# F32 downs and row-wise values with fixed tokens on both halves of the array, a last norm on 128 partitions, and weight blocks issued without a limit

### Which function is being tuned?

```python
def reference(...):                       # SEQ = 512, D_MODEL = 1024, D_FF = 2816, CONV_WIDTH = 3, all f32
    h = x @ w_in + b_in                   # stick-breaking and forgetting q, k, v, forget logits, two gates
    ...                                   # two attention branches, 8 heads each, gated and merged, times w_out
    x = layer_norm(DEEPNORM_ALPHA * x + mix, ln1_g, ln1_b)
    u_gate, u_val = split(x @ w_up)       # 2816 channels each
    a = gelu(causal_depthwise_conv(u_gate, w_conv, b_conv)) * u_val
    ffn = a @ w_down
    x = layer_norm(DEEPNORM_ALPHA * x + ffn, ln2_g, ln2_b)
```

### What was edited?

- Weights and activations of the downs stay f32; no high and low parts are written. For each down the 64 tokens are fixed and the two halves of 512 output channels move, one on each 64-column half of the array, into partitions 0 to 63 and 64 to 127 of one bank.
- The values of the first 16 channel blocks come from 16 blocks of rows of `w_up` (128 rows x 1024 channels): tokens fixed, weights moving, on both halves; ScalarE copies each group of eight, and TensorE turns it back with 16 transposes in all. The last six channel blocks keep the old form.
- Downs come eight or more channel blocks behind their gate, two for each of the last six.
- The last norm works on 128 partitions x 512 channels; two small products bring the statistics of the halves together.
- The stream loses its limit of four blocks under way, and the ring has 37 slots, not 33.

```diff
 MAIN = SEQ // N_CORES
 HALO = CONV_WIDTH - 1
 NQ = HALO + MAIN
-LAG = 4
-A_SLOTS = 7
-LAG_END = 4
+A_SLOTS = 10
+G_SLOTS = 10
+GROUP = 8
+N_ROWS = 2 * GROUP
+DOWNS = {f: [f - GROUP] for f in range(GROUP, 2 * GROUP)}
+DOWNS.update({16: [8, 9], 17: [10, 11], 18: [12, 13], 19: [14, 15], 20: [16, 17], 21: [18, 19]})
+ACTIVATES = {f: [f - GROUP] for f in range(GROUP, 2 * GROUP)}
+ACTIVATES.update({16: [8, 9, 10, 11], 17: [12, 13, 14, 15], 18: [16, 17], 19: [18], 20: [19], 21: [20, 21]})
...
-FFN, STREAM = [], []
+FFN = []
 for _f in range(FB):
-    FFN += [("gate", _f), ("val", _f)] + ([("down", _f - LAG)] if _f >= LAG else [])
-    STREAM += [("gate", _f), ("val", _f)] + ([("down", _f - LAG + 1)] if _f >= LAG - 1 else [])
-FFN += [("down", _f) for _f in range(FB - LAG, FB)]
-STREAM += [("down", _f) for _f in range(FB - LAG + 1, FB)]
-N_UP = {block: N_FFN + i for i, block in enumerate(STREAM)}
-N_BLOCKS = N_FFN + len(STREAM)
+    FFN += [("gate", _f), ("rows" if _f < N_ROWS else "val", _f)] + [("down", _d) for _d in DOWNS.get(_f, ())]
+FFN += [("down", FB - 2), ("down", FB - 1)]
+N_UP = {block: N_FFN + i for i, block in enumerate(FFN)}
+N_BLOCKS = N_FFN + len(FFN)
 RING = 23
-IN_FLIGHT = 4
-X_SLOTS, H_SLOTS = 8, 2
+X_SLOTS, H_SLOTS = 12, 2
 SLOTS = RING + X_SLOTS + H_SLOTS
...
     x_at = top
     ring_x = at("ring_x", [P, X_SLOTS, 1024], f32, x_at)
-    ring_x_lo = at("ring_x_lo", [P, X_SLOTS, 1024], f32r, x_at)
+    w_hi = new("w_hi", [P, HI_SLOTS, 1024], f32r)
...
                     used(sp, n_key(UNITS - 1))
-                if n >= RING:
-
-                    arrived(sp, n - IN_FLIGHT)
...
-                        sp.dma_start(ln_rows[0:MAIN, r, :], rows[1 + r, :].partition_broadcast(MAIN)).then_inc(row_in, 16)
-            for h in range(2):
-                cs = slice(512 * h, 512 * (h + 1))
-                sp.wait_ge(y_done, h + 1)
-                sp.dma_start(out[:, cs], y[0:MAIN, cs]).then_inc(stored, 16)
+                        for e in range(2):
+                            sp.dma_start(ln_rows[rows_of(e), r, :],
+                                         rows[1 + r, 512 * e:512 * (e + 1)].partition_broadcast(MAIN)).then_inc(row_in, 16)
+            sp.wait_ge(y_done, 1)
+            for e in range(2):
+                sp.dma_start(out[:, 512 * e:512 * (e + 1)], y[rows_of(e), :]).then_inc(stored, 16)
             sp.wait_ge(stored, 2 * 16)
 
...
-                nc.scalar.activation(gelu[:, f % 2, :], conv[:, f % 2, :], ACT.Gelu).then_inc(gelu_done, 1)
-                if f >= LAG - 1:
-                    high(N_UP["down", f - LAG + 1])
-            for f in range(FB - LAG + 1, FB):
-                high(N_UP["down", f])
+                if f >= G_SLOTS:
+
+                    act.wait_ge(act_ready, f - G_SLOTS + 1)
+                nc.scalar.activation(gelu[:, f % G_SLOTS, :], conv[:, f % 2, :], ACT.Gelu).then_inc(gelu_done, 1)
+                if f in (GROUP - 1, N_ROWS - 1):
+
+                    used(act, N_UP["rows", f])
+                    if f > GROUP:
+                        act.wait_ge(rows_turned[0], 1)
+                        act.wait_ge(rows_turned[1], 1)
+                    nc.scalar.activation(row_values[:], bank(ROWS_BANK + f // GROUP), ACT.Copy).then_inc(rows_out, 1)
             table(SET_LN_EXP)
...
 
-
-            for h in range(2):
-                if h == 0:
-                    act.wait_ge(down_half, 1)
-                else:
-                    used(act, N_BLOCKS - 1)
-                cs = slice(512 * h, 512 * (h + 1))
-                nc.scalar.activation(y_low[0:MAIN, cs], bank(DOWN_BANK + h)[MAIN:2 * MAIN, :], ACT.Copy).then_inc(low_done, 1)
-            act.wait_ge(y_aggred, 1)
-            nc.scalar.activation(s_log[0:MAIN], bn_mv[0:MAIN, 1:2], ACT.Ln, bias=ln_eps[0:MAIN]).then_inc(s_logged, 1)
+            act.wait_ge(s_summed, 1)
+            nc.scalar.activation(s_log[:], s_whole[:], ACT.Ln, bias=ln_eps[:]).then_inc(s_logged, 1)
             act.wait_ge(s_logged, 1)
-            nc.scalar.activation(s_r0[0:MAIN], s_log[0:MAIN], ACT.Exp, scale=-0.5).then_inc(s_rooted, 1)
-            nc.scalar.activation(s_var[0:MAIN], bn_mv[0:MAIN, 1:2], ACT.Identity, bias=eps_half[0:MAIN],
-                                 scale=-0.5).then_inc(s_vared, 1)
+            nc.scalar.activation(s_r0[:], s_log[:], ACT.Exp, scale=-0.5).then_inc(s_rooted, 1)
 
...
-            def down_low(f):
-
-                n = N_UP["down", f]
-                dve.wait_ge(hi_ready, SPLIT_INDEX[n] + 1)
-                nc.vector.tensor_tensor(low(n), raw(n), plain(high_of(n)),
...
-                                        ALU.subtract).then_inc(down_lo_ready, 1)
+            for e in range(2):
+                cs, others = rows_of(e), rows_of(1 - e)
+                nc.vector.tensor_scalar(half_sum[:, cs], ident[:, cs], 0.5, None, ALU.mult)
+                nc.vector.tensor_copy(half_diff[:, cs], ident[:, others]).then_inc(halves_set, 1)
 
             def activate(f):
 
-                j = f % 2
                 dve.wait_ge(gelu_done, f + 1)
-                used(dve, N_UP["val", f])
-                nc.vector.tensor_tensor(a_raw[:, j, :], bank(VAL_BANK + j)[:, 0:MAIN], gelu[:, j, :],
-                                        ALU.mult).then_inc(act_ready, 1)
-                dve.wait_ge(act_ready, f + 1)
+                if f < N_ROWS:
+                    dve.wait_ge(rows_turned[f % GROUP // 4], f // GROUP + 1)
+                    values = turned_place(f)
+                else:
+                    used(dve, N_UP["val", f])
+                    values = bank(VAL_BANKS[f - N_ROWS])[:, 0:MAIN]
                 if f >= A_SLOTS:
 
                     used(dve, N_UP["down", f - A_SLOTS])
-                part = a_parts[:, f % A_SLOTS, :]
-                nc.vector.tensor_copy(part[:, 0:MAIN], a_raw[:, j, :]).then_inc(a_high, 1)
-                dve.wait_ge(a_high, f + 1)
-                nc.vector.tensor_tensor(part[:, MAIN:2 * MAIN], a_raw[:, j, :], plain(part[:, 0:MAIN]),
-                                        ALU.subtract).then_inc(a_split, 1)
+                nc.vector.tensor_tensor(a[:, f % A_SLOTS, :], values, gelu[:, f % G_SLOTS, :], ALU.mult).then_inc(act_ready, 1)
 
             for f in range(FB):
...
                     nc.vector.scalar_tensor_tensor(conv[:, j, :], bank(GATE_BANK + j)[:, tap:tap + MAIN], col[:, c:c + 1],
                                                    conv[:, j, :], ALU.mult, ALU.add).then_inc(after, 1)
-                if f > 0:
-                    activate(f - 1)
-                if f >= LAG - 1 and f - LAG + 1 not in POOL_DOWNS:
-                    down_low(f - LAG + 1)
-            activate(FB - 1)
-            for f in range(FB - LAG + 1, FB):
-                if f not in POOL_DOWNS:
-                    down_low(f)
-
-            m = slice(0, MAIN)
-            for h in range(2):
-                cs = slice(512 * h, 512 * (h + 1))
-                dve.wait_ge(low_done, h + 1)
-                nc.vector.tensor_tensor(y[m, cs], bank(DOWN_BANK + h)[m, :], y_low[m, cs], ALU.add).then_inc(y_added, 1)
-                dve.wait_ge(y_added, h + 1)
-                nc.vector.bn_stats(bn_parts[m, h, :], y[m, cs]).then_inc(y_stated, 1)
-            dve.wait_ge(y_stated, 2)
-            nc.vector.bn_aggr(bn_mv[m, :], bn_parts[m].rearrange("p a b -> p (a b)")).then_inc(y_aggred, 1)
-            dve.wait_ge(y_aggred, 1)
-            dve.wait_ge(row_in, 2 * 16)
-            nc.vector.scalar_tensor_tensor(y[m, :], y[m, :], bn_mv[m, 0:1], ln_rows[m, 0, :], ALU.subtract,
+                for d in ACTIVATES.get(f, ()):
+                    activate(d)
+                if f == 1:
+
+                    dve.wait_ge(halves_set, 2)
+                    nc.vector.scalar_tensor_tensor(half_diff[:], half_diff[:], -0.5, half_sum[:], ALU.mult,
+                                                   ALU.add).then_inc(halves_set, 1)
+                    dve.wait_ge(halves_set, 3)
+                    nc.vector.scalar_tensor_tensor(half_sum[:], half_sum[:], 2.0, half_diff[:], ALU.mult,
+                                                   ALU.subtract).then_inc(halves_set, 1)
+
+            used(dve, N_UP["down", FB - 1])
+            nc.vector.bn_stats(bn_parts[:], bank(DOWN_BANK)).then_inc(y_stated, 1)
+            dve.wait_ge(y_stated, 1)
+            nc.vector.bn_aggr(bn_mv[:], bn_parts[:]).then_inc(y_aggred, 1)
+            dve.wait_ge(y_met, 1)
+            nc.vector.tensor_copy(y_mv[:, 0:3], bank(STAT_BANK)[:, 0:3]).then_inc(y_merged, 1)
+            dve.wait_ge(y_merged, 1)
+            nc.vector.scalar_tensor_tensor(s_whole[:], y_mv[:, 2:3], y_mv[:, 2:3], y_mv[:, 1:2], ALU.mult,
+                                           ALU.add).then_inc(s_summed, 1)
+            dve.wait_ge(row_in, 4 * 16)
+            nc.vector.scalar_tensor_tensor(y[:], bank(DOWN_BANK), y_mv[:, 0:1], ln_rows[:, 0, :], ALU.subtract,
                                            ALU.mult).then_inc(y_gained, 1)
```

(143 more changed lines are left out.)

23 lines of the change are left out of this document (4 added, 19 removed).

### Where does the old version spend its time?

One profiled execution on the slowest core, in us unless ns is written; L12 is line 12 of the kernel. 1 busy time (PEld: TensorE's weight loads), 2 busy tenths in 40 slices (PEclk: granted clock), 3 DMA queues, 4 the chain that ended last, 5 costly groups with the idle time before them and its releaser, 6 DMA issues.

```text
span 269.0 us, 7596 instructions; the slowest of 8 cores (261.9 to 269.0 us)
## 1 busy us (share of the span) xinstructions
PE 242.7 (90%) x3224; PEld 189.3 (70%) x3225; DVE 174.0 (65%) x366; ACT 111.3 (41%) x173; POOL 46.1 (17%) x23
## 2 busy tenths in 40 slices
PE   8899999998999999999998799894999969999650
PEld 3788888886777888887787633394977758888430
DVE  1429911678879889887688820753466763776675
ACT  3456212133672475455247600222244442454731
POOL 0659914500024007002000000000000000000600
PEclk9999999999999999999999889998899998999997
DMA  5999999999997666958497999999999999995001
GB/s 130 295 354 310 327 342 316 296 330 277 306 294 219 222 211 193 257 205 244 169 282 211 301 291 304 293 304 309 309 311 310 290 325 321 319 294 199 0 2 40
DMA packets 20169, 69.35 MB, mean 258 GB/s; under 512 B 2273, under 2 KB 2529, under 8 KB 20135
## 3 DMA queue, kind: packets, MB, share of 16 engines
q1 hardware_dynamic: 20135, 68.86, 82.4%
HBM read 68.58 MB, written 0.26 MB: 256 GB/s over the span
## 4 chain that ended last, share of the span: by engine, by line
PE 77%; DVE 12%; issue 5%; ACT 3%; DMA 2%; SPq 0%; DVEq 0%; ACTq 0%
PE ps L867 74%; DMA ring<-w_stream_in 2%; PE ps L1009 2%; DVE sb_t L719 1%; DVE ring_lo L803 1%; DVE a_parts L818 1%; DVE k_parts L686 1%; DVE r_parts L774 1%; DVE bn_parts L845 1%; DVE k_sums L630 1%; DVE y L843 0%; DVE r_rows L771 0%; DVE sb_t L722 0%; DVE sb_z L697 0%; DVE f_low L622 0%
## 5 line engine op out<-in xcount | busy, mean ns | idle before, releaser
L430 POOL TENSOR_TENSOR ring_lo<-ring,w_hi 128x1024 fp32r<-128x1024 f32 x17 | 42.1, 2492 | 206.3 <-ACT w_hi L449 198.9
L867 PEld LDWEIGHTS ps<-x1T,ring 128*64 128x64 f32 x960 | 30.9, 139 | 11.2 <-issue 11.2
L867 PE MATMUL ps<-x1T,ring 128*64 128x66 f32 (+1 forms) x960 | 33.1, 226 | 6.3 <-issue 6.2
L449 ACT ACTIVATE w_hi<-ring 128x1024 fp32r<-128x1024 f32 x24 | 25.0, 1051 | 21.5 <-PE ps L867 15.3
L867 PE MATMUL ps<-x_hi,w_hi 128*128 128x512 f32 x72 | 29.0, 403 | 0.0
L867 PE MATMUL ps<-x_lo,w_hi 128*128 128x512 f32 x72 | 28.2, 391 | 0.0
L867 PE MATMUL ps<-own,ring 128*64 128x66 f32 x768 | 25.6, 222 | 0.0
L867 PEld LDWEIGHTS ps<-own,ring 128*64 128x64 f32 x768 | 23.9, 137 | 1.7 <-issue 1.6
L583 DVE TENSOR_TENSOR x_lo<-x_raw,x_hi 128x512 fp32r<-128x512 f32 x8 | 16.3, 2061 | 13.5 <-ACT x_hi L454 13.4
L867 PE MATMUL ps<-x_hi,ring_lo 128*128 128x512 f32 x64 | 24.9, 389 | 0.0
L828 DVE SCALAR_TENSOR_TENSOR conv<-ps,col,conv 128x64 f32<-128x64 f32 x44 | 12.5, 284 | 18.9 <-ACT conv L548 17.7
(11 more groups left out here) (129 smaller groups left out, 397.8 us busy)
## 6 DMA issues: line engine op xcount, KB each, us to landing
ring<-w_stream_in SPq DMA_DIRECT2D x102, 512.0 KB, 7.2
ring_x<-w_stream_in SPq DMA_DIRECT2D x16, 512.0 KB, 6.8
x_raw<-xT_in SPq DMA_DIRECT2D x8, 256.0 KB, 10.5
ring_h<-w_stream_in SPq DMA_DIRECT2D x4, 512.0 KB, 6.4
ring<-w_stream_in SPq DMA_DIRECT2D x2, 256.0 KB, 4.3
vb_row<-rows_in SPq DMA_DIRECT2D x1, 512.0 KB, 9.6
ln_rows<-rows_in SPq DMA_DIRECT2D x2, 256.0 KB, 8.3
own<-x_own_in SPq DMA_DIRECT2D x1, 264.0 KB, 14.6
```

What stands on the lines that cost most here:

```text
L430: nc.gpsimd.tensor_tensor(low(n), raw(n), plain(high_of(n)), ALU.subtract).then_inc(lo_ready, 1)
L449: nc.scalar.activation(high_of(n), raw(n), ACT.Copy).then_inc(hi_ready, 1)
L867: return nc.tensor.matmul(out_, lhs, rhs, start=start, stop=stop, skip_group_check=True)
```

### How fast was the old version?

| | us |
|---|---|
| time, median of 3 | 271.39 |
| time of the profiled execution | 270.85 |
| its span, slowest core | 269.0 |
| spans of the eight cores | 261.9 to 269.0 |
| TensorE busy, of the span | 242.7 (90%) |
| VectorE busy | 174.0 |
| ScalarE busy | 111.3 |
| weights and inputs moved per core | 69.35 MB, mean 258 GB/s |

### What was predicted before the run?

The saturated weight stream was to bound the kernel, with TensorE's shortened work meeting it: last product at about 248 us, 7 us behind it, a span of 255 us, plus 1.9 us between span and time: 257 us, range 253 to 262.

### What happened to the run time?

New time over old: 0.9476, so faster.

The changed kernel takes 256.87 us (median of 4 runs, 255.97 to 257.83) where the kernel before took 271.02 us beside it: ratio 0.9476, 95% interval 0.9438 to 0.9514. The forecast was 257 us. On a second chip the same kernel took 255.70 us against 270.80 us, ratio 0.9446 (0.9402 to 0.9491). All times measured here are medians of the executions in which the cores of neither die fell behind at a lower granted clock; the 267.66 us that some forecasts quote for the kernel without row-wise values is a median with two slower executions in it.

What follows compares the result with a forecast made beforehand.

Steps and rivals of the forecast that it cites:

- The halves overlap: Downs and row blocks: f32 products of 512 columns run two at a time on the array halves, 0.9 us for both.
- the strongest rival: Downs and row blocks take 1.8 us without overlap; TensorE needs 34 us more, time about 290 us; chance of slower 0.04.
- A down: 1.65 to 0.9 us, 16 us in all: Channel mixing: four split products, about 1.65 us a down, become 0.9 us for both halves; 16 us less over 22.
- TensorE's work: 72 us and a few stalls, to 247 or 250 us: Channel mixing: from 174.5 us TensorE has some 72 us of work and a few stalls, ending at 247 or 250 us.
- waits for splits: Channel mixing before the change: TensorE is late, 13 us between last weights and last product, and waits for splits.
- The row form: 4 us less for the products, 2 us more for turning them: Values in channel mixing: 16 row blocks take 0.9 instead of about 1.15 us, 4 us less; turning costs about 2 us.
- The stream doesn't get faster: Weight stream in channel mixing: stays at about 310 GB/s until about 246 us, limited by rate, not four blocks under way.
- TensorE meets the stream: End of channel mixing: TensorE's work ends with the weight stream, the last product at about 248 us.
- From where the chain leaves TensorE to the end: 9.4 to 7 us: Behind the last product: copy, adds, a statistics pass and half a scaling go, about 3.3 us; meeting of halves adds 1.

### Why was the prediction right, and where it was not?

**The time.** 257 us was forecast and 256.87 measured. The mechanism that was named, less TensorE work in the downs, is one of two main causes; the other was not foreseen, and several terms were wrong with errors that made up for each other. That the number came out so close is in part luck.

**The main cause.** The channel mixing on TensorE, from its first product to its last, took 69.4 us in the mean of the eight cores instead of 81.9. Two reasons share this: f32 downs need less of TensorE than split ones, and TensorE waits less for its own instructions, which are fetched by DMA beside the weight stream. Four kernels between the two tell them apart (means of the eight cores, us; the last column is idle time without a semaphore behind it):

| kernel | stretch | busy | idle | of it, no semaphore |
|---|---|---|---|---|
| before | 81.9 | 73.8 | 8.1 | 4.7 |
| before, without the limit on weight blocks under way | 87.0 | 74.8 | 12.2 | 8.7 |
| f32 downs, new norm, 37 slots, all values from column blocks, with the limit | 76.2 | 65.6 | 10.5 | 9.5 |
| the same without the limit | 80.6 | 66.2 | 14.4 | 13.9 |
| changed kernel, limit put back | 70.6 | 64.6 | 6.0 | 0.5 |
| changed kernel | 69.4 | 64.0 | 5.4 | 0.8 |

The f32 downs (with the norm and the four more slots, which no run tried apart) take about 8 us of busy time and give 2 back in stops: 6 us of the stretch. The row-wise values, with the later downs that go with them, take about 5.5 us more with the limit and 11 without it: four fifths of that is idle time, and the rest is busy time of cores that were granted less than 1.00. By the times the kernel with f32 downs and no row-wise values, without the limit, stood at 266.4 us, only 1.1% below the kernel before.

The stops last up to 2.9 us and come after each 250 or so records of products and weight loads. With the same instructions and most of the weight stream left out they vanished, and the kernel took 247.56 us. In the traces every stop of 0.8 us or more between 178 and 244 us (20 before, 62 with f32 downs and column values without the limit) ends 1.0 to 1.8 us behind the landing of a 16,384-byte transfer of kind "instruction"; for example one landed at 199.58 us and TensorE, which stopped at 199.71, went on at 201.13. So the row form helps because a column block takes 64 products and weight loads and a row block 8, and the channel mixing 2,160 records instead of 3,021. That the transfers come late because weights are queued ahead of them is inferred: a trace has their start and not the time at which they were asked for. What speaks for it is that the stops are shorter with fewer weights queued (7.1 to 11.5 us by core instead of 10.9 to 16.3) and all but gone with a light stream (0 to 1.1 us). The Trainium skill ("Runtime: NRT & Kernel Launch", section "Instruction fetch mechanics") says that an engine's instructions are refilled in blocks of 256 over a DMA queue of its own, and that crossing a block is mostly hidden. The queue and the spacing here agree; hidden it is not, at 11 to 16 us in the kernel with f32 downs and column values.

**The halves overlap.** The forecast inferred from the 64-column products that two f32 products on the two halves of the array run at once also with 512 columns, and named the opposite as the strongest rival, with 290 us. Right: 88 records of 0.6 us were busy for 22.6 us in all, and from the start of a down to the next block it is 0.86 us.

**A down: 1.65 to 0.9 us, 16 us in all.** The new cost was right (0.86 us), the old one wrong. It was taken as four times the mean length of a record, 0.39 to 0.47 us, but these records start 0.23 to 0.34 us apart and overlap: from the start of a split down to the start of the next block the kernel before took 1.13 us. The downs gave 0.27 us each, 6 us in all. Gate and value of a channel block, whose column form the forecast priced the same before and after, went from 2.02 to 1.87 us together, 3 us more in all. At a granted clock of 1.00 TensorE's busy time fell by 8 to 9 us (72.1 to 72.9 before, 63.7 to 64.4 after); the core that was slowest before had 2 us more to lose, as it was granted 0.96 in this stretch.

**TensorE's work: 72 us and a few stalls, to 247 or 250 us.** The last product ended at 247.75 us, but by another sum. The 72 us came from the busy times of groups, which overlap each other; it was 64.2 us, with 6.2 idle 70.4, and the slowest core began 2.9 us later than the 174.5 us that were taken over, which is a matter of the core and so luck.

**The kernel before "waits for splits".** Only in part: of its 10.5 us idle on the slowest core 3.6 were waits for the low parts of weight blocks, and 6.9 were stops for instructions. And 259.6 us is where the first half of the last downs ended, not the last product, which ended at 260.5.

**The row form: 4 us less for the products, 2 us more for turning them.** This step failed. A row block costs 0.86 us, near the 0.9 that was put, but a column block cost 1.01 us and not 1.15, and 0.94 beside f32 downs; the old cost was again the busy time of a group that overlaps others. The turns took 0.9 us. What is left is nothing: busy time is 64.2 us with the row form and 64.0 us without it on cores with a clock of 1.00, and the first downs wait 3.5 us for their activations. The worth of the row form is about 4% of the time (ratio 0.9893 without it, 0.9476 with it; with the limit in both kernels 2%, 0.9763 and 0.9556), nearly all of it in stops that didn't happen. The forecast carried the idle time of the kernel before over as "a few stalls"; it didn't ask what they were or what would lengthen them.

**"The stream doesn't get faster, since its rate limits it and not the four blocks under way."** Wrong: from 150 to 235 us the cores moved 328 GB/s in the mean, where it was 311 before; with the limit of four put back it was 316. DMA engines that show as busy for 0.97 or more of the time in both could still move 4% more with a deeper queue. But the deeper queue also delays instructions: taking the limit away from the kernel before, alone, made it 2.2% slower (275.17 us). In the changed kernel, which needs fewer instructions, the same step gains about 1% instead, little more than the noise.

**TensorE meets the stream.** Right. With eight blocks cut to a quarter at the end of the stream the time stayed (255.97 us); with 5 to 6 us less of gate products it fell to 253.66 us, by 1.4 to 2.2 us as the ratios have it.

**From where the chain leaves TensorE to the end: 9.4 to 7 us.** 7.75 measured. What was to go went (about 3.3 us); what was added was 1.6 us, not 1: the product that brings the halves together took 1.03 us on this core, then a copy, a sum and a larger subtraction.

### What carries over to other kernels?

Where TensorE works in many small products beside a saturated stream of weights, count its instructions as well as its busy time: idle time without a semaphore behind it, at a regular spacing of about 250 instructions, was a wait for instructions here, and the DMA view settles it: look for an instruction transfer that lands shortly before each stop ends. Fewer and longer products, fewer blocks in the queue and a lighter stream each shortened it; less arithmetic in the downs alone lengthened it. Take the cost of a block from its start to the next block's start, as group busy times and record lengths overlap and made the old forms look dearer than they were. Judge a change of form by busy and idle time of the stretch apart, and at the same granted clock, since here the row form left the busy time where it was and took 9 of 14 us of idle time. A limit on the transfers under way that costs the stream 4% can still be what feeds the engine: try it in each kernel anew.

### What did the runs show of the hardware that was not expected?

- Under a full weight stream without a limit the instruction transfers of TensorE, 16,384 bytes or about 256 instructions each, came some 7 us apart, and TensorE went on 1.0 to 1.8 us after one had landed; the same 3,024 records of products and weight loads took 79.3 us under it and 61.6 us beside a light one, where they came 4.7 us apart.
- A wait on a semaphore that has long been met costs issue time that products of 1 us don't hide when there are 24 of them: 912 of them made the kernel 19.7 us longer, about 22 ns each in the end, and about 0.45 us for each group ahead of a down.
- The small f32 products that join the statistics, two of 2 and 1 columns, took 1.03 us on the slowest core, where the clock granted from 248 to 250 us was 0.50, the level of 1.2 GHz, and 0.62 us on six of the eight cores. On the slowest core TensorE had been busy for 0.92 us of 2 from 244 to 246, while it waited for the last weights.
